# A decoder layer on eight cores: the key bias joins the second scores pass, and ScalarE scales the probabilities

## What was changed

The bf16 bias pass goes, and with it `selb` and `nb3`. The second pass of the scores now multiplies `ql`, whose upper half is the low queries and whose lower half picks two rows of the head, with a new tile `kbias`, whose upper half is a copy of the head's keys (made by ScalarE, anew for each head) and whose lower half holds the high and low part of the bias of all heads. Head 0 takes the same two passes as the others, where it had one pass in full float32. Scaling the probabilities moves from VectorE to ScalarE; VectorE still makes the reciprocal. The first half unit of weights is loaded and split in three pieces (256, 256 and 512 columns a partition) where it was two (256 and 768), the last one behind the second tile of x. The suffix sums wait for the low part of the later sums only where it is first used. The diff, shortened:

```diff
...
@@ -191,7 +191,8 @@
 LATER_BANKS, GX_BANKS = [3, 4, 5, 3, 4], [3, 4, 5, 0]
-VT_CLEARED, ALR_FILLED, Q_FIRST_CLEARED, KD_CLEARED, QL_CLEARED = 2, 4, 8, 9, 11
+VT_CLEARED, ALR_FILLED, QBLK_CLEARED, KD_CLEARED = 2, 4, 7, 8
+BIAS_HIGH, BIAS_LOW = 64, 96
 def used_up(u):
...
@@ -349,10 +352,9 @@
         lfT = keep("lfT", [FH, NS])
         NBS = top[0]
         nb = keep("nb", [FH, NS])
-        nbm = nc.alloc_sbuf_tensor_at("nbm", [FH, NS], BF16, offset=NBS)
         vbs = over(NBS, top[0] - NBS)("vbs", [P, 2, GV])
         ks1 = nc.alloc_sbuf_tensor_at("ks1", [P, NS], F32R, offset=NBS)
-        nb3, selb = keep("nb3", [P, NS], BF16), keep("selb", [P, FH * P], BF16)
+        kbias = keep("kbias", [P, NS], F32R)
         ALR = top[0]
         alrT = keep("alrT", [LG_ROWS, NS], F32R)
         sumh = [nc.alloc_sbuf_tensor_at("sumh01", [P, 2, GK], F32R, offset=ALR),
...
@@ -454,8 +455,9 @@
                 sp.dma_start(xs[0][:, part], xsrc[:, 0, part]).then_inc(sem(f"x_first{c}"), 16)
                 if c == 0:
                     sp.dma_start(raw[0][:, 0:first], IN["w_all0"][0][:, 0:first]).then_inc(sem("w_first"), 16)
-            sp.dma_start(raw[0][:, first:whole], IN["w_all0"][0][:, first:whole]).then_inc(sem("w_raw0"), 16)
+            sp.dma_start(raw[0][:, first:2 * first], IN["w_all0"][0][:, first:2 * first]).then_inc(sem("w_second"), 16)
             inputs(1)
+            sp.dma_start(raw[0][:, 2 * first:whole], IN["w_all0"][0][:, 2 * first:whole]).then_inc(sem("w_raw0"), 16)
             sp.wait_ge(sem("x_first2"), 16)
             inputs(2)
             sp.wait_ge(sem("w_raw0"), 16)
@@ -466,7 +468,7 @@
             for k in range(KT - 2, KT):
                 inputs(k)
             weights_half(3)
-            for dst, src in [(consts[:, :, :], IN["consts"]), (selb[:, :].bitcast(F32), IN["sel"]), (bf[:, :], IN["b_f"]),
+            for dst, src in [(consts[:, :, :], IN["consts"]), (bf[:, :], IN["b_f"]),
                              (wa2[:, :], IN["w_a2"]), (half[:, :], IN["half"]), (gng[:, :], IN["gng"]),
                              (lnp[:, :, :], IN["lnp"]), (nb[:, :], IN["kmask"]), (sst[:, :, :], IN["state"])]:
                 sp.dma_start(dst, src).then_inc(sem("set"), 16)
@@ -633,7 +635,9 @@
                     for n_pass, (w, x) in enumerate([(high, xh), (low, xh), (high, xl)]):
                         if u == U_K0:
-                            if n_pass < 2:
+                            if n_pass < 2 and k == 1:
+                                pe.wait_ge(sem(f"w_first_{('high', 'low')[n_pass]}"), 2)
+                            elif n_pass < 2:
                                 pe.wait_ge(sem(f"w_{('high', 'low')[n_pass]}"), k // (KT // 2) + 1)
                             if n_pass != 1:
                                 pe.wait_ge(sem("x_low" if n_pass else "x_high"), x_made(k))
@@ -716,6 +720,7 @@
                             tails = lgh[:, MINE - 1, :], lgl[:, MINE - 1, :]
                         else:
                             n = 5 if t == LAST else t
+                            pe.wait_ge(sem("lg_low"), 2)
                             tails = sumh[n >= 2][:, n - 2 * (n >= 2), :], suml[:, n, :]
                         for n, tail in enumerate(tails):
                             last = mm(out, ones_r[:, 0:r], tail, start=False, stop=(n == 1))
@@ -733,7 +738,8 @@
                 tr(out[:, 32 * i:32 * i + LROWS], kb[0:LROWS, LAST, dims], ident[0:LROWS, 0:LROWS])
                 last = tr(out[:, 64 + 32 * i:64 + 32 * i + LROWS], lg[0:LROWS, LAST, dims], ident[0:LROWS, 0:LROWS])
             turn_done(last)
-            pe.wait_ge(sem("lg_split"), 5)
+            pe.wait_ge(sem("lg_split"), 1)
+            pe.wait_ge(sem("lg_low"), 1)
             for i in range(5):
                 suffix(i)
             pe.wait_ge(sem("k_read"), 2)
@@ -835,27 +841,22 @@
             def scores(h):
+                pe.wait_ge(sem("ks_high"), 3 * h + 3)
+                pe.wait_ge(sem("kq_low"), 3 * h + 3)
+                pe.wait_ge(sem("kbias_high"), h + 1)
                 if h > 0:
-
-                    pe.wait_ge(sem("ks_high"), 3 * h)
-                    pe.wait_ge(sem("kq_low"), 2 * h)
-                    pe.wait_ge(sem("cleared"), QL_CLEARED)
                     pe.wait_ge(sem("probs_ready"), h)
-                passes = [(q_first, kT[:, 0, :])] if h == 0 else [(q, ks[h % 2]) for q in (qs[h % 2], ql[h % 2])]
-                for n, (q, k) in enumerate(passes):
+                keys_of = ks[h % 2] if h > 0 else ks_first
+                for n, (q, k) in enumerate([(qs[h % 2], keys_of), (ql[h % 2], kbias)]):
                     for c in range(CH):
-                        mm(psum[:, c, 0:CW], q[:, :], k[:, CW * c:CW * c + CW], start=(n == 0), stop=False)
-                for c in range(CH):
-                    mm(psum[:, c, 0:CW], selb[:, P * h:P * h + P], nb3[:, CW * c:CW * c + CW], start=False,
-                       stop=(c < CH - 1))
+                        mm(psum[:, c, 0:CW], q[:, :], k[:, CW * c:CW * c + CW], start=(n == 0),
+                           stop=(n == 1 and c < CH - 1))
                 at = OWN - CW * (CH - 1)
                 mm(psum[:, CH - 1, at:at + P], identb[:, :], causalb[:, :], start=False, stop=True)\
                     .then_inc(sem("scores_full"), 1)
             pe.wait_ge(sem("nb_ready"), 1)
             pe.wait_ge(sem("k_read"), 3)
             pe.wait_ge(sem("fin_ready"), 8)
-            pe.wait_ge(sem("cleared"), Q_FIRST_CLEARED)
-            pe.wait_ge(sem("q_first_ready"), 1)
             scores(0)
             own("rb", 0)
@@ -1183,8 +1184,11 @@
                 do(xh[:, 0, part], xs[0][:, part], ACT.Copy).then_inc(sem("x_high"), 1)
             for k in range(1, KT):
                 if k == 1:
+                    act.wait_ge(sem("w_second"), 16)
+                    do(wh0[:, first:2 * first], raw[0][:, first:2 * first], ACT.Copy).then_inc(sem("w_first_high"), 1)
+                if k == 2:
                     act.wait_ge(sem("w_raw0"), 16)
-                    do(wh0[:, first:whole], raw[0][:, first:whole], ACT.Copy).then_inc(sem("w_high"), 1)
+                    do(wh0[:, 2 * first:whole], raw[0][:, 2 * first:whole], ACT.Copy).then_inc(sem("w_high"), 1)
                 if k == 3:
                     high(1)
                 if k == KT - 2:
@@ -1354,15 +1358,32 @@
                     act.wait_ge(sem("pt_full"), 3 * h)
                 do(probs[:, :].rearrange("p (c n) -> p c n", c=CH), psum[:, 0:CH, 0:CW], ACT.Exp, bias=nmx[:, h:h + 1],
                    accum_out=psums[:, h:h + 1]).then_inc(sem("probs_ready"), 1)
+            def split_q(h):
+                rows = head_rows(h)[0]
+                for some in head_rows(h):
+                    do(qs[h % 2][some, :], qT[rows, h // 2, 0:P], ACT.Copy).then_inc(sem("ks_high"), 1)
+
+            def beside_bias(h):
+                do(kbias[0:DH, :], kT[head_rows(h)[0], h // 2, :], ACT.Copy).then_inc(sem("kbias_high"), 1)
+            act.wait_ge(sem("state_full"), 2)
+            act.wait_ge(sem("gx_low"), 8)
+            do(ks_first[0:DH, :], kT[0:DH, 0, :], ACT.Copy).then_inc(sem("ks_high"), 1)
             for i in range(2):
                 read(("qb", i), qbT[:, i, :], ACT.Copy, scale=GDK ** -0.5)
+                if i == 0:
+                    beside_bias(0)
             for i in range(4):
                 read(("q", i), qT[:, i, :], ACT.Copy, scale=DH ** -0.5)
                 if i == 0:
                     act.wait_ge(sem("turn_read"), READ["q", 0])
-                    do(q_first[0:DH, :], qT[0:DH, 0, 0:P], ACT.Copy).then_inc(sem("q_first_ready"), 1)
+                    split_q(0)
+            def scaled(h):
+                act.wait_ge(sem("rinv_ready"), h + 1)
+                do(probs[:, :], probs[:, :], ACT.Copy, scale=rinv[:, h:h + 1]).then_inc(sem("probs_scaled"), 1)
             act.preload_act_table_set(EXPS)
             probabilities(0)
+            beside_bias(1)
+            scaled(0)
             act.preload_act_table_set(SILU)
             read(("rb", 0), silr[:, 0, :], ACT.Silu)
@@ -1379,12 +1400,11 @@
             def split_head(h):
-                if h >= 3:
+                if h >= 2:
                     act.wait_ge(sem("scores_full"), h - 1)
-                j, (rows, others) = h // 2, head_rows(h)
-                do(ks[h % 2][rows, :], kT[rows, j, :], ACT.Copy).then_inc(sem("ks_high"), 1)
-                for some in (rows, others):
-                    do(qs[h % 2][some, :], qT[rows, j, 0:P], ACT.Copy).then_inc(sem("ks_high"), 1)
+                rows = head_rows(h)[0]
+                do(ks[h % 2][rows, :], kT[rows, h // 2, :], ACT.Copy).then_inc(sem("ks_high"), 1)
+                split_q(h)
             act.wait_ge(sem("turn_read"), READ["q", 3])
             act.wait_ge(sem("fin_ready"), 8)
             split_head(1)
@@ -1437,6 +1457,10 @@
                 read(("ga", h), sg[:, h, 0, :], ACT.Exp, scale=-1.0)
                 if h + 1 < FH:
```

(75 more changed lines are left out.)

## The computation

```python
def block(args):
    qi, ci, pi = args
    s = jnp.einsum('bqhd,bkhd->bhqk', qi, k).astype(jnp.float32) * scale
    s = s + ci[..., None] - c_keys[:, :, None, :]
    mask = (pos[None, :] <= pi[:, None]) & (pos[None, :] >= pad)
    s = jnp.where(mask, s, NEG_INF)
    p = jax.nn.softmax(s, axis=-1).astype(v.dtype)
    return jnp.einsum('bhqk,bkhd->bqhd', p, v)
```

## Where the time went without the edit

| | |
|---|---|
| time, median of 3 runs | 423.46 us (421.67 to 424.19) |
| time of the profiled execution | 421.76 us |
| its span, slowest of 8 cores (core 7) | 420.0 us (the cores 417.7 to 420.0) |
| granted TensorE clock, all cores | 0.991 to 0.996 |
| TensorE matmul busy | 407.5 us (97%) |
| TensorE weight load busy | 386.3 us (92%) |
| VectorE busy | 242.5 us (58%) |
| ScalarE busy | 176.3 us (42%) |
| GpSimd busy | 67.0 us (16%) |
| chain that ended last, TensorE's share | 89% |

### Profiler output for the unedited kernel

One profiled execution on the slowest core, in us unless ns is written; L12 is line 12 of the kernel. 1 busy time (PEld: TensorE's weight loads), 2 busy tenths in 40 slices (PEclk: granted clock), 3 DMA queues, 4 the chain that ended last, 5 costly groups with the idle time before them and its releaser, 6 DMA issues.

```text
span 420.0 us, 7982 instructions; the slowest of 8 cores (417.7 to 420.0 us)
## 1 busy us (share of the span) xinstructions
PE 407.5 (97%) x3239; PEld 386.3 (92%) x3239; DVE 242.5 (58%) x380; ACT 176.3 (42%) x340; POOL 67.0 (16%) x75
## 2 busy tenths in 40 slices
PE   7899999998999999999999999999999999999993
PEld 4899999998999999999999896999999999999992
DVE  3556101746965760044679998763788555666555
ACT  4455117484543611227645768300664233322240
POOL 0002230032112013433930552000000000000000
PEclk9999999999999999999999999999999999999998
DMA  7985200120495644299999533359929999999601
GB/s 165 285 238 183 76 3 2 23 80 4 148 302 188 192 154 167 73 319 311 357 323 339 210 113 101 102 154 321 345 85 299 313 352 333 348 293 342 226 2 50
DMA packets 25670, 83.15 MB, mean 198 GB/s; under 512 B 4008, under 2 KB 5697, under 8 KB 25506
## 3 DMA queue, kind: packets, MB, share of 16 engines
q1 hardware_dynamic: 23122, 75.45, 55.9%
q0 software_dynamic: 2512, 7.20, 5.2%
HBM read 81.23 MB, written 1.40 MB: 197 GB/s over the span
## 4 chain that ended last, share of the span: by engine, by line
PE 89%; DMA 4%; DVE 3%; ACT 2%; POOL 1%; issue 1%; SPq 0%; DVEq 0%
PE psum L813 33%; PE psum L642 6%; PE psum L665 6%; PE psum L667 6%; PE psum L666 6%; PE psum L1096 2%; PE psum L899 2%; PE psum L1098 2%; PE psum L1100 2%; PE psum L847 2%; DMA xs<-xT 2%; PE psum L890 2%; PE psum L1016 2%; PE psum L1021 2%; PE psum L764 2%; PE psum L763 2%
## 5 line engine op out<-in xcount | busy, mean ns | idle before, releaser
L665 PE MATMUL psum<-wh,xh 128*128 128x256 f32 (+1 forms) x208 | 59.4, 286 | 0.0
L666 PE MATMUL psum<-wl,xh 128*128 128x256 f32 (+1 forms) x208 | 59.0, 284 | 0.0
L667 PE MATMUL psum<-wh,xl 128*128 128x256 f32 (+1 forms) x208 | 59.0, 284 | 0.0
L813 PEld LDWEIGHTS psum<-x,far 128*128 128x128 f32 x464 | 53.1, 191 | 0.5
L813 PE MATMUL psum<-x,far 128*128 128x129 f32 x464 | 53.4, 274 | 0.0
L665 PEld LDWEIGHTS psum<-wh,xh 128*128 128x128 f32 x208 | 39.2, 188 | 0.1
L666 PEld LDWEIGHTS psum<-wl,xh 128*128 128x128 f32 x208 | 39.2, 188 | 0.0
L667 PEld LDWEIGHTS psum<-wh,xl 128*128 128x128 f32 x208 | 39.2, 188 | 0.0
L813 PE MATMUL psum<-xown,far 128*128 128x129 f32 x288 | 35.1, 276 | 0.0
L813 PEld LDWEIGHTS psum<-xown,far 128*128 128x128 f32 x288 | 33.3, 191 | 0.5 <-ACT rden L1176 0.2
L1565 DVE TENSOR_TENSOR wl<-raw,wh 128x1024 fp32r<-128x1024 f32 (+1 forms) x20 | 24.1, 1232 | 10.5 <-ACT wh L1161 10.4
(11 more groups left out here) (396 smaller groups left out, 905.5 us busy)
## 6 DMA issues: line engine op xcount, KB each, us to landing
far<-w_ffn SPq DMA_DIRECT2D x33, 512.0 KB, 16.2
raw<-w_all SPq DMA_DIRECT2D x19, 512.0 KB, 5.5
far<-w_own SPq DMA_DIRECT2D x18, 512.0 KB, 19.6
far<-w_down SPq DMA_DIRECT2D x17, 512.0 KB, 16.5
near<-w_ffn SPq DMA_DIRECT2D x11, 512.0 KB, 11.9
near<-w_own SPq DMA_DIRECT2D x8, 512.0 KB, 17.1
xs<-xT SPq DMA_DIRECT2D x7, 522.0 KB, 6.9
far<-w_merge SPq DMA_DIRECT2D x6, 512.0 KB, 16.9
```

Of the source, the lines that this page charges most:

```text
L665: mm(out, xh[:, k, cols_of(t)], high[:, k, :], start=(k == 0), stop=False)
L666: mm(out, xh[:, k, cols_of(t)], low[:, k, :], start=False, stop=False)
L667: last = mm(out, xl[:, k, cols_of(t)], high[:, k, :], start=False, stop=(k == KT - 1))
L813: ins = mm(out, w[:, k, :], x[:, k, :], start=(k == 0), stop=(k == w.shape[1] - 1))
```

## A guess before measuring

TensorE was taken as the bound, busy 48.00 of 48.00 us in the heads' stage. Gains of 4.8 us against stalls of 5.8 us put the time about 1 us higher, at 424.5 us, range 419.5 to 429.

## On the chip

The kernel now needs 1.8% more time.

| | before | after |
|---|---|---|
| time, median | 422.56 us (421.6 to 424.19) | 429.81 us (429.37 to 430.92) |
| ratio | | 1.018, interval 1.0146 to 1.0215 |
| span of the profiled execution, slowest core | 420.0 us | 428.4 us (core 2; the cores 423.3 to 428.4) |
| ScalarE busy | 176.3 us | 194.0 us |
| VectorE busy | 242.5 us | 236.3 us |

What follows compares the result with a forecast made beforehand.

Steps and rivals of the forecast that it cites:

- 4.8 us gained: TensorE in the heads' stage: 4.5 us from the score passes, perhaps 0.3 us from the finer wait of the suffix sums.
- 5.8 us of stalls: TensorE waiting for ScalarE's late bank reads: 2.3 us after head 0, 1.9, 0.8 and some 0.8 us in the rounds.
- the stalls of the later rounds: Fourth and fifth rounds, where ScalarE has most to do: TensorE waits some 0.8 us together.
- the weights in three pieces: First weights: no effect, since TensorE's stall there is for a later x tile, whose place in the byte stream is unchanged.
- about 15 us of new ScalarE work: Heads' stage, per head: a copy of keys (1.07 us) and a 128x1044 scaling (estimated 1.1 us), where 19 us were free.
- the panels behind head 0: After head 0: first silr panel's read comes about 2.3 us later, the following ones with it; 2.3 us of stalls.
- the second matmul on gsq: First round: ScalarE's read of sg slips behind the new work, and this matmul waits about 1.9 us.
- the next round: Round after the first, with its small pieces: TensorE waits 0.8 us.
- the fourth and fifth: Rounds where ScalarE has most to do: some 0.8 us of TensorE waits together.
- its way to slower: Every round: ScalarE's queue becomes the limit, VectorE's reciprocal arrives late too; stalls reach 10 us, kernel takes 429 us.
- the 4.5 forecast for these passes: Scores on TensorE: dropped bias pass saves 3.2 us over seven heads, head 0's replaced full-precision pass 1.3 us.
- The finer wait of the suffix sums: Ahead of the suffix sums: waiting for the low part only at first use gives perhaps 0.3 us.

## Afterwards

### Why the prediction was wrong

Forecast was 424.5 us, 1 us above 423.46 us, the kernel before in its first three executions, as the balance of 4.8 us gained and 5.8 us of stalls. The measured time is 429.8 us, 7.25 us above the 422.56 us of the kernel before, outside the range. The way in which the scaling costs time was foreseen, and so was the direction of the balance. What failed is the price: the stalls of the later rounds were put at 0.8 us and measured 3.7, the clock that falls after stalls was no term of the sum, and the weights in three pieces were put at nothing and cost 1.3 us by themselves. Of the gain nothing was left either: new waits of 3.7 us, in part behind the copy of the keys, took it back.

**The main cause is the place of the scaling in ScalarE's queue.** With the scaling of the probabilities given back to VectorE, and nothing else undone, the kernel took 422.95 us, 1.0035 times the time before, where the whole change had 1.018. ScalarE's 1.17 us a head stand ahead of its reads of the two PSUM banks through which TensorE's panels and small pieces go in turn; TensorE waits for the banks. That mainly the place counts and not the load is shown by the kernel in which ScalarE does the same work but reads the banks first: 424.49 us, ratio 1.006. The prediction set about 15 us of new ScalarE work, which spreads over the 83 us of the whole stage, against the 19 us that were free in a window of 48; ScalarE was far from full (34.6 of 48 us busy after the change), and TensorE waited all the same.

**Stalls: the mechanism was right, the term too small.** The prediction went through the queue and put 2.3 us on the panels behind head 0, 1.9 us on the second matmul on gsq, 0.8 us on the next round and 0.8 us on the fourth and fifth. The waits measured on core 2 are 1.6, 1.6 and 0.8 us for the first three, not far from it, and 3.7 us, not 0.8, for the rounds from the fourth on: 0.9 and 1.1 us at the pieces L944 and L954, 0.9 us for the read of the mixed values, 0.8 us for the copy beside the bias. In all core 2 waited 7.7 us in the stage of the heads, the other cores 7.4 to 8.1. The wait at L944 came through an engine that the prediction had named only in its way to slower, VectorE:

```profile
235.70 2.29 DVE L1898 TENSOR_REDUCE ss<-kc 128x32 f32<-128x2048 f32 x1
...
238.16 0.15 DVE L1855 RECIPROCAL rinv<-psums 128x1 f32<-128x1 f32 x1
...
238.35 1.17 ACT L1382 ACTIVATE probs<-probs,rinv 128x1044 f32<-128x1044 f32 x1 [1.33 <-DVE rinv L1855]
...
239.43 0.26 ACT L1177 ACTIVATE sg<-psum 128x129 f32<-128x129 f32 x1
...
239.74 0.30 PE L944 MATMUL psum<-consts,ss 128*64 128x128 f32 x1 [0.90 <-ACT sg L1177]
```

ScalarE stands still for 1.33 us because the reciprocal waits behind VectorE's sum of 2.29 us, then scales, and only then reads the bank that TensorE wants. A step handed to another engine, whose input stays on the first, takes over the queues of both. That way to slower was priced at stalls of 10 us and 429 us; the measured time lies near it partly by luck, as the stalls were smaller and the clock and the pieces of weights, which it didn't have, made up the rest.

**The clock was not in the sum.** After the waits TensorE runs at half the clock for a while (windows of core 2: length, busy PE, granted clock, DMA share, GB/s):

```profile
219.00:220.00 1.00, 1.00 (x10) 0.91 0.96 336
220.00:221.00 1.00, 1.00 (x13) 0.50 1.04 356
221.00:222.00 1.00, 1.00 (x5) 0.50 0.92 291
222.00:223.00 1.00, 1.00 (x6) 0.50 0.98 340
223.00:224.00 1.00, 1.00 (x7) 0.50 1.03 315
```

0.50 is 1.2 GHz, 1.00 is 2.4. TensorE was busy without a gap in these microseconds; it had waited 1.56 us at 208.2 and 0.81 us at 217.3. Six of eight cores had such a stretch in the stage of the heads; in the kernel before, where TensorE never waited there, none had. The two without it waited as long (8.1 us) and needed 89.2 us for the stage, five others 89.8 to 90.2 and core 2, the slowest, 91.5; so the clock cost the cores 0.6 to 2.3 us. In the kernel that reads the banks first all cores waited 4.0 us, and the three that dropped their clock took 1.6 us longer than the five others. A stall can therefore cost more than its length. The Trainium skill says in "TensorE: Matmul & The Clock Gate", Part 1, on the HAM clock gate, that the throttled state is the default, and activity releases it. The trace fits in that the clock fell to 0.50 after waits and stayed at 1.00 in this stage on all cores of the kernel before.

**The pieces of weights were not free.** The prediction gave them nothing, since the fourth tile of x has the same place in the stream of bytes. It overlooked that the load queue itself waits for the last piece before it issues the next load. That issue moved from 7.83 to 9.83 us on core 0, and the tile behind it came 2.1 us later; before, and after:

```profile
7.83 0.33 SPq L443 DMA_DIRECT2D raw<-w_all  x1
...
15.92 1.08 ACT L1193 ACTIVATE xh<-xs 128x1044 fp32r<-128x1044 f32 x1 [0.31 <-DMA xs<-xT]
```
```profile
9.83 0.33 SPq L444 DMA_DIRECT2D raw<-w_all  x1
...
18.03 1.07 ACT L1197 ACTIVATE xh<-xs 128x1044 fp32r<-128x1044 f32 x1 [0.86 <-DMA xs<-xT]
```

TensorE's wait for it grew from 0.5 to 2.8 us on this core. The pieces alone, put into the kernel before, made it 1.0031 times as long (1.0009 to 1.0052), 1.3 us. By the traces the scores of head 0 started 0.8 us later with the pieces alone, and 2.2 us later after the whole change; the difference isn't explained. Over four traced kernels with three pieces 18 of 32 cores ran at a mean clock of 0.94 in the first 30 us, over four with two pieces 6 of 32.

**The gain was counted rightly on TensorE, but the price of the bias pass's replacement too small.** From the first matmul of the scores to the mask it took 2.2 us before for head 0 and 1.5 us for each other head. After the change the scores of head 0 read:

```profile
188.18 0.72 PE L852 MATMUL psum<-ks_first,qs 128*128 128x348 f32 x3
188.74 0.64 PE L852 MATMUL psum<-kbias,ql_even 128*128 128x348 f32 x3
189.22 0.23 PE L855 MATMUL psum<-causalb,identb 128*128 128x128 bf16 x1
```

That is 1.04 us, and mostly 1.03 to 1.07 for another head at the full clock, so some 4.3 us less in all, beside the 4.5 forecast for these passes. The finer wait of the suffix sums, put at 0.3 us, has no run of its own. With the key bias in the second pass as the only change (VectorE scales, the weights come in two pieces; the finer wait stays) the kernel took 422.53 us, ratio 1.0019 (0.9993 to 1.0044): nothing of 4.8 us; TensorE waited 3.7 us in the stage of the heads, where it never had. With ScalarE's copy of the keys beside the bias left out as well (heads 1 to 7 then multiply the keys of head 0 there, and their scores lack part of their low order) it took 419.47 us, ratio 0.9928. So work taken from TensorE does shorten the kernel, and the copy, 1.07 us a head in ScalarE's queue, took some 3 to 4 us of it by the times (1.6 us by one trace of each, 83.5 against 81.9 us for the stage; the difference isn't explained). Without the copy 1.6 to 2.5 us of waits were left, so some 2 of the 4.8 us didn't come either. That those waits stand where VectorE is late, up to 1.5 us behind its subtractions and 1.0 us behind its reciprocal of the gates and its reading of the turned probabilities, is read from the trace, and was not tested by a run.

The parts don't add up fully: 83.4 us for the stage before, less 4.3 us of work, plus 8.1 us of waits is 87.2 us, where the cores at full clock needed 89.2. The 2.0 us between are not attributed; the recorded waits are only the gaps between matmuls.

### What to carry to other kernels

Before work is moved from a busy engine to one that has time left, look at what stands behind the new place in its queue: a read that frees a buffer of the bounding engine is worth more than the share of busy time says, and such reads go first. Where the moved step takes an input from the engine that it left, it waits for that engine's queue as well. When a load is cut into pieces, look for whoever waits for the last piece, the issuing queue included.

### What the runs showed of the hardware

VectorE's subtractions took very different times. In the kernel with the key bias as the only change, 64x1044 took 1.24 us four times and 2.09, 2.20 and 2.35 us once each, and 64x128 took 0.28 to 0.29 us or 1.25 to 1.37 us. Each long one begins while GpSimd works on two inputs from SBUF: its products from 201.26 to 213.37 us and its subtractions from 233.76 and from 242.20 us. The last group, on core 4:

```profile
242.24 2.35 DVE L1773 TENSOR_TENSOR ks<-kT,ks 64x1044 fp32r<-64x1044 f32 x1
...
244.51 1.36 DVE L1775 TENSOR_TENSOR ql_odd<-qT,qs 64x128 fp32r<-64x128 f32 x1
...
245.90 1.31 DVE L1779 TENSOR_TENSOR ql_odd<-consts 64x128 fp32r<-64x128 f32 x1
```
```profile
242.20 4.86 POOL L575 TENSOR_TENSOR vcl<-vc,vch 128x512 fp32r<-128x512 f32 x3 [2.52 <-ACT vch L1487]
```

TensorE's next scores started at 247.32 us, behind the last of these and 0.73 us late. The third of the three is the new work that fills the picking rows of `ql`. The Trainium skill tells in "SBUF — State Buffer", section "Who interferes with whom", that a VectorE instruction with two inputs from SBUF contends with a GpSimd instruction that reads SBUF. The trace fits, with 1.36 us beside 0.28 for 64x128; no run took GpSimd's work away to show it.
